# First block: seven stages between the projection and the splitting of the heads put into one, their weights loaded during the projection

**Profiler page.** The page is one execution under the profiler, slowest core; times in us unless marked ns, Lnnn a source line. Parts: engine busy times, 40 slices in busy tenths (PEclk is TensorE's granted clock), DMA queues, the critical chain, the costliest instruction groups (busy, mean ns, idle before and its releaser), DMA issues. The chain is left out here.

```text
span 3400.4 us, 40696 instructions
## 1 busy us (share of the span) xinstructions
PE 3159.8 (93%) x15630; PEld 2637.7 (78%) x15630; DVE 1773.4 (52%) x2610; ACT 1246.8 (37%) x1722; POOL 253.2 (7%) x234
## 2 busy tenths in 40 slices
PE   8769899999988999999879999999899989799997
PEld 6658788788777888888668888888777788688886
DVE  3346566536884534358755333485456464353333
ACT  3226333324364322244453222355244534232221
POOL 0001000000400000004000000001000172000000
PEclk8879999999999999999989999899999989899998
DMA  4110322222112332222122332233233401332221
GB/s 147 62 39 1 112 93 93 96 88 91 51 42 84 99 99 94 91 89 75 31 80 90 96 99 99 74 119 106 82 103 134 137 17 51 124 99 93 93 99 50
DMA packets 182322, 290.76 MB, mean 86 GB/s; under 512 B 12141, under 2 KB 113089, under 8 KB 181658
## 3 DMA queue, kind: packets, MB, share of 16 engines
q1 hardware_dynamic: 182169, 288.71, 26.2%
HBM read 268.61 MB, written 10.60 MB: 82 GB/s over the span
## 5 line engine op out<-in xcount | busy, mean ns | idle before, releaser
L516 DVE TENSOR_TENSOR w_lo<-ring,w_hi 128x2048 fp32r<-128x2048 f32 (+2 forms) x219 | 498.6, 2277 | 611.1 <-ACT w_hi L510 610.8
L343 PE MATMUL psum<-h_hi,w_hi 128*128 128x512 f32 x1824 | 718.1, 394 | 2.1 <-SPq L126 1.5
L345 PE MATMUL psum<-h_hi,w_lo 128*128 128x512 f32 x1824 | 711.1, 390 | 0.0
L344 PE MATMUL psum<-h_lo,w_hi 128*128 128x512 f32 x1824 | 711.1, 390 | 0.0
L510 ACT ACTIVATE w_hi<-ring 128x2048 fp32r<-128x2048 f32 (+2 forms) x219 | 413.8, 1889 | 670.9 <-PE psum L345 660.1
L343 PE MATMUL psum<-s_hi,w_hi 128*128 128x512 f32 x1088 | 434.9, 400 | 53.0 <-DVE w_lo L516 29.6
L345 PE MATMUL psum<-s_hi,w_lo 128*128 128x512 f32 x1088 | 431.4, 397 | 0.0
L344 PE MATMUL psum<-s_lo,w_hi 128*128 128x512 f32 x1088 | 430.8, 396 | 0.0
L343 PEld LDWEIGHTS psum<-h_hi,w_hi 128*128 128x128 f32 x1824 | 343.1, 188 | 82.1 <-issue 10.1
L344 PEld LDWEIGHTS psum<-h_lo,w_hi 128*128 128x128 f32 x1824 | 343.1, 188 | 72.5 <-issue 2.4
L345 PEld LDWEIGHTS psum<-h_hi,w_lo 128*128 128x128 f32 x1824 | 343.0, 188 | 72.4
(11 more groups left out here) (453 smaller groups left out, 3873.6 us busy)
## 6 DMA issues: line engine op xcount, KB each, us to landing
ring<-in_w_in SPq DMA_DIRECT2D x66, 1024.0 KB, 5.0
ring<-in_w_up SPq DMA_DIRECT2D x44, 1024.0 KB, 5.2
ring<-in_w_down SPq DMA_DIRECT2D x33, 1024.0 KB, 4.9
ring<-in_w_gate SPq DMA_DIRECT2D x22, 1024.0 KB, 5.3
ring<-in_w_ffn_in SPq DMA_DIRECT2D x22, 1024.0 KB, 5.1
ring<-in_w_out SPq DMA_DIRECT2D x16, 1024.0 KB, 5.2
ring<-in_w_ffn_down SPq DMA_DIRECT2D x11, 1024.0 KB, 4.8
second_k_hi<-second_k_hi SPq DMA_DIRECT2D x32, 128.0 KB, 2.2
```

The costliest lines, as they stand in the source:

```text
L343: nc.tensor.matmul(bank, l_hi, r_hi, start=start, stop=False)
L344: nc.tensor.matmul(bank, l_hi, r_lo, start=False, stop=False)
L345: return nc.tensor.matmul(bank, l_lo, r_hi, start=False, stop=stop)
L516: self.core.nc.vector.tensor_tensor(lo, self.core.raw(s, a)[:, :, 0:n], hi.bitcast(F32), ALU.subtract).then_inc(r.split[s], 1)
```

**Timings so far.**

- median of 3 runs: 3394.86 us (3390.46 to 3399.76)
- profiled execution, its own time: 3402.2 us
- its span in the trace: 3400.4 us
- busy in the span: PE, DVE, ACT, POOL: 3159.8, 1773.4, 1246.8, 253.2 us
- mean granted clock of PE: 0.961
- DMA: 290.76 MB, mean 86 GB/s

**Computes.**

```python
def _rms_norm(x, g):
    xf = x.astype(jnp.float32)
    y = xf * lax.rsqrt(jnp.mean(xf * xf, axis=-1, keepdims=True) + EPS)
    return (y * g.astype(jnp.float32)).astype(x.dtype)
...
def _compress(tok, pe, w1, b1, w2):
    B, G, T, D = tok.shape
    nc = (T - CMP_BLOCK) // CMP_STRIDE + 1
    idx = jnp.arange(nc)[:, None] * CMP_STRIDE + jnp.arange(CMP_BLOCK)[None, :]
    blk = (tok[:, :, idx] + pe).reshape(B, G, nc, CMP_BLOCK * D)
    return jax.nn.gelu(blk @ w1 + b1) @ w2
...
def _sgu(uv, sgu_norm, sgu_w, sgu_b):
    B, T, _ = uv.shape
    u, v = jnp.split(jax.nn.gelu(uv), 2, axis=-1)
    v = _rms_norm(v, sgu_norm).reshape(B, T // CHUNK, CHUNK, GMLP_GROUPS, GMLP_GROUP_DIM)
    w = sgu_w * jnp.tril(jnp.ones((CHUNK, CHUNK), sgu_w.dtype))
    z = jnp.einsum('gij,bcjge->bcige', w, v) + sgu_b.T[:, :, None]
    return u * z.reshape(B, T, D_GMLP)
...
def first_block(...)
    B, T, _ = x.shape
    G, R = NSA_KV_HEADS, NSA_GROUP
    for l in range(DEPTH):
        h = _rms_norm(x, attn_norm[l])
        proj = h @ w_in[l]
        q, kc, vc, ks_, vs, kw, vw, gl, uv = jnp.split(proj, SPLITS, axis=-1)
        q = _rms_norm(q.reshape(B, T, G, R, D_HEAD), q_norm[l]) * (D_HEAD ** -0.5)
        q = jnp.transpose(q, (0, 2, 3, 1, 4))
        k_cmp = _rms_norm(_compress(_heads(kc, B, T), cmp_pe_k[l], cmp_w1_k[l], cmp_b1_k[l], cmp_w2_k[l]), k_norm_cmp[l])
        v_cmp = _compress(_heads(vc, B, T), cmp_pe_v[l], cmp_w1_v[l], cmp_b1_v[l], cmp_w2_v[l])
        k_slc = _rms_norm(_heads(ks_, B, T), k_norm_slc[l])
        v_slc = _heads(vs, B, T)
        k_win = _rms_norm(_heads(kw, B, T), k_norm_win[l])
        v_win = _heads(vw, B, T)
        gates = jnp.transpose(jax.nn.sigmoid(gl.reshape(B, T, G, R, N_BRANCH)), (0, 2, 3, 1, 4))
        o_nsa = _nsa(q, k_cmp, v_cmp, k_slc, v_slc, k_win, v_win, gates, rel_bias)
        o_sgu = _sgu(uv, sgu_norm[l], sgu_w[l], sgu_b[l])
        x = x + jnp.concatenate([o_nsa, o_sgu], axis=-1) @ w_out[l]
        x = x + _conv_ffn(_rms_norm(x, ffn_norm[l]), w_up[l], conv_w[l], conv_b[l], w_down[l])
    return x
...
def reference(...)
    x = first_block(x, ...)
    x = second_block(x, ...)
    return third_block(x, ...)
```

**Modification.** One stage, `heads_stage`, takes the place of seven: the norms of the heads, the turning of the spatial weights, the spatial unit, the turning of the compression's inputs, the compression, the norm of the compressed keys and the scaling of the columns. Inputs of the compression are turned first; its first product starts as its windows are ready; the norms run beside it, with all squares on ScalarE and all sums on VectorE; the gain of the spatial unit is multiplied in with its norm; the mask is multiplied in as the turned weights leave PSUM; keys are scaled by GpSimd and queries by VectorE. The weights go to places in the work region and are loaded by the projection's stage, behind its own last weights, and that stage waits for them at its end. The scratch of the new stage lies in the ring. Below, lines of the three removed functions and of the old calls are left out.

```diff
-def head_norms(core, views, at, loads=(), following=None):
...
-def compress_stage(core, ident, w1_of, w2, turned, pe_cols, b1_cols, keys_to, blocked, pads, at):
...
-def spatial_stage(core, pr, w_T, keep, gain_row, bias_cols, mixed, col, loads):
...
+def heads_stage(core, ident, pr, w1, w2, w_sgu, gain_row, keep, pe_cols, b1_cols, sgu_cols, heads_cols, kc, blocked, pads, mixed):
     nc = core.nc
     pairs_n = CMP_BLOCK // 2
     N = KV * CMP_N
+    tiles = CMP_HIDDEN // P
+    width = D_GMLP // SGU_GROUPS
+    pair = [core.ring(KV * T * kind, KV, T) for kind in range(2)]
+    blocks = core.ring(2 * KV * T, 2 * pairs_n, N)
+    at = 2 * KV * T + 2 * pairs_n * N
+    hid, plain = core.ring(at, 4, N), core.ring(at + 4 * N, 2, CMP_HIDDEN)[0:N]
+    at += 4 * N + 2 * CMP_HIDDEN
+    w_T = core.ring(at, SGU_GROUPS, P)
+    at += SGU_GROUPS * P
+    sq_q, sq_v = core.ring(at, TT, D_Q), core.ring(at + TT * D_Q, TT, D_GMLP)
+    sq_k = [core.ring(at + TT * (D_Q + D_GMLP) + TT * D_KV * b, TT, D_KV) for b in range(2)]
+    at += TT * (D_Q + D_GMLP + 2 * D_KV)
+    ms_v, ms_q = core.ring(at, 3, TT), core.ring(at + 3 * TT, 3, TT * Q_HEADS)
+    at += 3 * TT + 3 * TT * Q_HEADS
+    ms_k = core.ring(at, 3, 2 * TT * KV)
+    at += 6 * TT * KV
+    sq_c, ms_c = core.ring(at, KV, DH)[0:CMP_N], core.ring(at + KV * DH, 3, KV)[0:CMP_N]
+    k_cols = (KS_COL, KW_COL)
+    heads = lambda v, h: v.rearrange("p (h d) -> p h d", h=h)
+    v_of = lambda t: pr[:, t, V_COL:V_COL + D_GMLP]
+    q_of = lambda t: pr[:, t, Q_COL:Q_COL + D_Q]
+    k_of = lambda b, t: pr[:, t, k_cols[b]:k_cols[b] + D_KV]
+    with stage(nc, "paired", "pair_act", "pair_dve", "sgu_turned", "w_ready", "blocks_ready", "plain_ready", "plain_stored",
+               "hidden_ready", "hidden_stored", "compressed", "squared", "summed", "mean_v", "root_v", "inverse_v", "gained",
+               "mean_h", "root_h", "inverse_h", "scaled", "scaled_pool", "mixed_ready", "gated", "cleared", "keys_ready",
+               "values_ready", "squared_c", "summed_c", "mean_c", "root_c", "inverse_c", "normed_c", "cols_ready") as (
+            block, paired, pair_act, pair_dve, sgu_turned, w_ready, blocks_ready, plain_ready, plain_stored,
+            hidden_ready, hidden_stored, compressed, squared, summed, mean_v, root_v, inverse_v, gained,
+            mean_h, root_h, inverse_h, scaled, scaled_pool, mixed_ready, gated, cleared, keys_ready,
+            values_ready, squared_c, summed_c, mean_c, root_c, inverse_c, normed_c, cols_ready):
+        @block.tensor
+        def _(pe):
+            for kind, lo in enumerate((KC_COL, VC_COL)):
+                for g in range(KV):
+                    for t in range(TT):
+                        mm = nc.tensor.transpose(core.bank(KV * kind + g)[0:DH, t * P:(t + 1) * P],
+                                                 pr[:, t, lo + g * DH:lo + (g + 1) * DH], ident)
+                    mm.then_inc(paired, 1)
+            for g in range(SGU_GROUPS):
+                mm = nc.tensor.transpose(core.bank(4 + g // 4)[:, g % 4 * P:(g % 4 + 1) * P], w_sgu[:, g, :], ident)
+                if g % 4 == 3:
+                    mm.then_inc(sgu_turned, 1)
+            for kind in range(2):
+                pe.wait_ge(blocks_ready, 4 * (kind + 1))
+                for c in range(pairs_n):
+                    mm = nc.tensor.matmul(core.bank(6 + kind)[0:N, 0:CMP_HIDDEN], blocks[:, kind * pairs_n + c, :],
+                                          w1[kind][:, c, :], start=(c == 0), stop=(c == pairs_n - 1))
+                mm.then_inc(plain_ready, 1)
+            pe.wait_ge(w_ready, 2)
+            pe.wait_ge(gained, TT)
+            pe.wait_ge(pair_act, 2 * KV)
+            pe.wait_ge(pair_dve, 2 * KV)
+            for g in range(SGU_GROUPS):
+                mm = nc.tensor.matmul(core.bank(g // 2)[:, g % 2 * TT * width:(g % 2 + 1) * TT * width], w_T[:, g, :],
+                                      pr[:, :, V_COL + g * width:V_COL + (g + 1) * width], start=True, stop=True)
+                if g % 2:
+                    mm.then_inc(mixed_ready, 1)
+            for kind in range(2):
+                pe.wait_ge(plain_stored, kind + 1)
+                for m in range(tiles):
+                    mm = nc.tensor.transpose(core.bank(4 + kind)[:, m * P:m * P + N], plain[:, kind, m * P:(m + 1) * P],
+                                             ident[0:N, 0:N])
+                mm.then_inc(hidden_ready, 1)
+            for kind in range(2):
+                pe.wait_ge(hidden_stored, tiles * (kind + 1))
+                for g in range(KV):
+                    for k in range(tiles):
+                        mm = nc.tensor.matmul(core.bank(6 + kind)[0:CMP_N, g * DH:(g + 1) * DH],
+                                              hid[:, 2 * kind + k, g * CMP_N:(g + 1) * CMP_N], w2[:, 2 * kind + k, :],
+                                              start=(k == 0), stop=(k == tiles - 1))
+                mm.then_inc(compressed, 1)
+        @block.scalar
+        def _(act):
+            def root(ready, ms, done):
+                act.wait_ge(ready, 1)
+                nc.scalar.activation(ms[:, 1, :], ms[:, 0, :], ACT.Sqrt).then_inc(done, 1)
+            for g in range(KV):
+                act.wait_ge(paired, g + 1)
+                nc.scalar.copy(pair[0][0:DH, g, :], core.bank(g)[0:DH, :]).then_inc(pair_act, 1)
+                nc.scalar.copy(pair[0][DH:P, g, 0:T - 1], core.bank(g)[0:DH, 1:T]).then_inc(pair_act, 1)
+            for t in range(TT):
+                nc.scalar.activation(sq_v[:, t, :], v_of(t), ACT.Square).then_inc(squared, 1)
+            for t in range(TT):
+                nc.scalar.activation(sq_q[:, t, :], q_of(t), ACT.Square).then_inc(squared, 1)
+            for b in range(2):
+                nc.scalar.activation(sq_k[b], pr[:, :, k_cols[b]:k_cols[b] + D_KV], ACT.Square).then_inc(squared, 1)
+            root(mean_v, ms_v, root_v)
+            act.wait_ge(mean_h, 2)
+            nc.scalar.activation(ms_q[:, 1, :], ms_q[:, 0, :], ACT.Sqrt).then_inc(root_h, 1)
+            nc.scalar.activation(ms_k[:, 1, :], ms_k[:, 0, :], ACT.Sqrt).then_inc(root_h, 1)
+            for n in range(2 * tiles):
+                act.wait_ge(hidden_ready, n // tiles + 1)
+                at_n = n % tiles * P
+                nc.scalar.activation(hid[:, n, :], core.bank(4 + n // tiles)[:, at_n:at_n + N], ACT.Gelu_apprx_tanh,
+                                     bias=b1_cols[:, n:n + 1]).then_inc(hidden_stored, 1)
+            root(mean_c, ms_c, root_c)
         @block.gpsimd
         def _(pool):
             nc.gpsimd.memset(blocked, 0.0).then_inc(cleared, 1)
             for pad in pads:
                 nc.gpsimd.memset(pad.bitcast(F32), 0.0).then_inc(cleared, 1)
+            pool.wait_ge(inverse_h, 2)
+            for b in range(2):
+                for t in range(TT):
+                    n = (b * TT + t) * KV
+                    nc.gpsimd.tensor_tensor(heads(k_of(b, t), KV), heads(k_of(b, t), KV),
+                                            ms_k[:, 2, n:n + KV].unsqueeze(2).broadcast_to([P, KV, DH]), ALU.mult
+                                            ).then_inc(scaled_pool, 1)
         @block.vector
         def _(dve):
+            v = nc.vector
+            def plain_copy(kind):
+                dve.wait_ge(plain_ready, kind + 1)
+                v.tensor_copy(plain[:, kind, :], core.bank(6 + kind)[0:N, 0:CMP_HIDDEN]).then_inc(plain_stored, 1)
+            v.tensor_scalar(heads_cols[0:DH, 1:4], heads_cols[0:DH, 1:4], heads_cols[0:DH, 0:1], DH ** -0.5,
+                            ALU.mult, ALU.mult).then_inc(cols_ready, 1)
+            for g in range(KV):
+                dve.wait_ge(paired, KV + g + 1)
+                v.tensor_copy(pair[1][0:DH, g, :], core.bank(KV + g)[0:DH, :]).then_inc(pair_dve, 1)
+                v.tensor_copy(pair[1][DH:P, g, 0:T - 1], core.bank(KV + g)[0:DH, 1:T]).then_inc(pair_dve, 1)
             half = pairs_n // 2
+            for kind, ready in enumerate((pair_act, pair_dve)):
+                dve.wait_ge(ready, 2 * KV)
                 for g in range(KV):
+                    x = pair[kind][:, g, :].rearrange("p (n s) -> p s n", s=CMP_STRIDE)
                     for hh in range(2):
                         c = kind * pairs_n + half * hh
+                        v.tensor_tensor(blocks[:, c:c + half, g * CMP_N:(g + 1) * CMP_N], x[:, 0:CMP_STRIDE:2, hh:hh + CMP_N],
+                                        pe_cols[:, c:c + half].unsqueeze(2).broadcast_to([P, half, CMP_N]), ALU.add
+                                        ).then_inc(blocks_ready, 1)
+            dve.wait_ge(sgu_turned, 2)
+            for n in range(2):
+                v.tensor_tensor(w_T[:, 4 * n:4 * n + 4, :], core.bank(4 + n).rearrange("p (g i) -> p g i", g=4),
+                                keep.unsqueeze(1).broadcast_to([P, 4, P]), ALU.mult).then_inc(w_ready, 1)
+            for t in range(TT):
+                dve.wait_ge(squared, t + 1)
```

(114 more changed lines are left out.)

54 lines of the change are left out of this document (removed).

**Outcome.** The edit saved 1.0% of the run time.

The changed kernel takes 3363.94 us (median of 4 runs, 3351.34 to 3365.98) against 3393.47 us before (4 runs): a ratio of 0.9898, 95% interval 0.9882 to 0.9914, faster by 1.0%. The medians alone are 29.5 us apart (0.9%). The profiled execution took 3365.98 us, and its span is 3364.0 us.

What follows compares the result with a forecast made beforehand. No engine was the limit: VectorE and TensorE took turns over 69.5 us. Overlapped in one stage, with TensorE's products to about 29 us and VectorE's tail to about 35, this becomes about 37, 32.5 us less: 3362 us, range 3352 to 3373.

Steps and rivals of the forecast that it cites:

- That the two engines' work overlaps: Between projection and first turning of the split heads: VectorE's norms and TensorE's compression, one after the other before, overlap in one stage.
- the sum: Projection's end to first turning of the split heads: 69.5 us become about 37 with barriers, 32.5 us less; time 3362 us.
- The points on the way: In the merged stage: first product some 6 us in, spatial product about 23, second product's end near 29, stage end about 35.
- VectorE's work about 30 us: In the merged stage: VectorE's work falls from 37.9 to about 30 us, losing squares and most of the separate gain.
- The separate gain: In the spatial unit's norm: VectorE loses most of this 4.5 us multiplication in the merged stage.
- waits 2 to 4 us for PE: In the merged stage: VectorE has waited 2 to 4 us for TensorE when the second product ends near 29 us.
- The moved loads make no wait: In the projection stage: 5 MB need 20 to 25 us, landing by about 141 us, before the projection ends near 149.
- The attention's clock as before: Behind the merged stage: attention starts after a similar TensorE pause, so its clock should be as before.
- The strongest contrary way: Projection's end and merged stage: loads, TensorE's half clock and GpSimd slowing VectorE eat the gain, about 3398 us; slower: chance 0.02.

**Why the prediction was right.**

**The main cause.** The kernel before spent 69.5 us, between the projection and the turning of the split heads, in seven stages in which VectorE and TensorE took turns: VectorE was busy 37.9 us and TensorE 30.9. In one stage they work at the same time, and the stretch is 36.0 us. Run back in the old order inside the one stage, with the weights still early, it is 49.7 us: 13.7 of the 33.5 us come from the order, that is, from the compression's product running beside the norms. The other 19.8 us come with the merging itself. By place, 12.4 of them lie in the part with the spatial unit, which shrank from 15.5 to 3.1 us as its turning and its product moved beside the norms and its gain went into the norm. By cause, VectorE's old squares and separate gain, put back into the one stage with the old order, cost 3.9 us, and six stage boundaries, put back alone into the changed kernel, cost 5.8 us with one small operation in each, 4.9 without. The remaining 11 us or so were not taken apart by a run; that the small overlap in the spatial unit is the main part of them is likely, not shown.

**That the two engines' work overlaps, and the sum (32.5 us less, 3362 us): right.** Forecast were 37 us for the stretch with its barriers, measured 36.0; the time came out at 3363.94 us, inside 3352 to 3373. The stretch lost 33.5 us and the medians of the whole time 29.5; the difference of 4 us is not explained, and it is within the 14.6 us that the changed kernel's four runs spread. The points on the way, in us from the first instruction of the merged stage: first product forecast at 6, measured 7.6 (153.25 against 145.67); spatial product 23 and 22.9; results of the compression 29 and 28.2; end 35 and 34.1. That the first product came 1.6 us late did not show, since its two halves took 15.5 us instead of 17: two errors that happened to cancel, which was luck.

**VectorE's work about 30 us: a little too high, and it did not matter.** It was 27.6 us. The separate gain was counted at the 4.5 us of its row, of which 2.2 were waiting beside a GpSimd operation: put back into the merged stage it took 2.29 us. But the sum did not need it to be right. With 4.6 us of VectorE's old work put back the stretch grew by 0.4 us only, while a product start delayed by 7 us, with the weights loaded inside the merged stage, made it 8.5 us longer. VectorE's copies and windows set the first 8.5 us of the stretch (TensorE waited 3.1 us for them), TensorE's chain sets the length from there to the compression's results, and VectorE's tail of about 6 us sets the rest. So VectorE's work is free only between the windows and the tail, and there only as far as its waits of 3.8 us in all reach. The prediction saw this in its sum (VectorE "waits 2 to 4 us for PE"; the trace has 3.8). What I expected of the kernel with the work put back, 3.5 to 5.5 us, forgot it and took VectorE for the limit; that failed. With the norms and the compression in turn, in one stage, the same work cost 3.9 us.

**The moved loads make no wait: right, and their worth was left unsaid.** They were issued from 111.8 to 126.8 us, and the projection ended at 144.7. With the loads early and the seven stages kept, the time did not change (ratio 1.0001, 0.9992 to 1.0011), since the loads had been hidden behind the engines' other work already. In the merged stage the first product starts so early that the same loads are waited for: loaded at the stage's start they cost 8.5 us of stretch in the trace. The whole times don't show it (3364.21 us and a ratio of 0.9920 with the late loads, 3363.94 us and 0.9898 with the early ones, and the intervals of the ratios overlap). The prediction counted the loads only as a possible cost; by the traces they are what lets the overlap start at once.

**The attention's clock as before: nearly.** The turning and splitting behind the merged stage took 11.4 us instead of 10.95, at a granted clock of 0.73 instead of 0.79, and up to the norm behind the output product 1.1 us of the gain were given back. Why the clock was lower there is not settled.

**The strongest contrary way did not come.** It supposed that the loads hold the projection's end and that TensorE works at the half clock. The last load was issued 18 us before the projection ended, and in the 21.75 us of the products the granted clock was 0.93 of 2.4 GHz.

**What the two profiles alone would have told wrong.** Their spans differ by 36.4 us, of which 4.7 stood ahead of the merged stage: the projection ended at 149.4 us before and 144.7 after, and at 144.5 to 148.3 in the traces of the six other kernels.

**What to carry to other kernels.**

Where two engines take turns over several stages, write down both chains for one merged stage, with the wait in each: the longer one in each part is the forecast, and work moved off the shorter one gains next to nothing (4.6 us of VectorE's work cost 0.4 us here, and 3.9 where the engines took turns). Loads that are hidden in the slow order need not be hidden in the fast one, so ask anew when each weight is first used. Compare stretches between two marks and not whole spans, since here the part ahead of the merged stage alone differed by 5 us between the traces.

**What the runs showed of the hardware.**

**VectorE and GpSimd blocked each other.** The gain as one multiplication of 128x2048 took 4.47 us before, where GpSimd's mask ran beside it, and 2.29 us when it was put back into the merged stage with nothing on GpSimd. With the gain row at its new place, but the seven stages kept and the mask on GpSimd, it was again 4.47, so the place is not the reason. The rows of the kernel before:

```profile
172.10 4.47 DVE L1915 TENSOR_TENSOR work<-work,ring 128x2048 f32<-128x2048 f32 x1 [0.78 <-PEq L130]
172.08 2.34 POOL L1902 TENSOR_TENSOR ring<-ring 128x1024 f32<-128x1024 f32 x1 [6.56 <-ACTq L127]
```

GpSimd began 0.02 us earlier. 2.34 + 2.29 = 4.63 us from its start would end at 176.7 us; VectorE's row ends at 176.6, as if it had waited for the whole of GpSimd's operation. The Trainium skill has the rule in its page "SBUF — State Buffer", section "Who interferes with whom": a VectorE instruction with two SBUF inputs contends with a GpSimd instruction that reads SBUF, and the pair of ports that the two share is an exclusive lock. The trace agrees, with 2.18 us added for a GpSimd row of 2.34. Between runs of smaller operations both sides lose a part. The first two rows are the query scaling and the key scaling side by side (one stage, old order), the others are the changed kernel's, where GpSimd had finished before VectorE began:

```profile
162.80 3.11 DVE L1896 TENSOR_TENSOR work<-work,ring 128x512 f32<-128x512 f32 x4
162.84 4.75 POOL L1851 TENSOR_TENSOR work<-work,ring 128x128 f32<-128x128 f32 x8 [12.93 <-DVE ring L1893]
```

```profile
169.60 2.90 POOL L1852 TENSOR_TENSOR work<-work,ring 128x128 f32<-128x128 f32 x8 [23.33 <-DVE ring L1910]
174.90 2.48 DVE L1928 TENSOR_TENSOR work<-work,ring 128x512 f32<-128x512 f32 x4
```

VectorE's four operations grew by 0.6 us and GpSimd's eight by 1.85. So 2.2 of the 12.4 us by which the spatial unit's part shrank are this block gone and not less arithmetic.

**TensorE's clock was higher right behind other products.** The same 16 rows of the spatial product took 6.58 us before, behind 5.7 us of idling and one short turning (the granted clock of that stage was 0.55, near the lower level of 1.2 GHz), and 3.72 us in the changed kernel, right behind 15 us of products (granted clock 1.00):

```profile
176.72 6.58 PE L1910 MATMUL psum<-work,ring 128*128 128x256 f32 x16 [5.72 <-DVE work L1915]
```

The length of the idling alone does not tell the cost: in the two kernels with one stage and the old order the same rows took 6.47 us behind 9.3 us of idling (clock 0.56) and 5.07 us behind 13.8 us (clock 0.72). An overlap that puts TensorE's short jobs one behind the other gains this as well, beyond the sum of the waits.
